# Differential attention: third and fourth score unit together, behind the second turned group and its values

## The diff under test

In TensorE's slot the score unit 2 moves from ahead of turned group 1 and the values of group 0 to behind them, so that it stands directly ahead of unit 3. The values of group 1 move from behind unit 4 to ahead of it. No other engine's order changes, and no work is added or left out.

```diff
                 df_scores(s, 1)
                 df_turn(s - 2, 0)
                 df_values((s - 2) * N_GR + 0 - 1)
-                df_scores(s, 2)
                 df_turn(s - 2, 1)
                 df_values((s - 2) * N_GR + 1 - 1)
+                df_scores(s, 2)
                 df_scores(s, 3)
                 df_turn(s - 2, 2)
+                df_values((s - 2) * N_GR + 2 - 1)
                 df_scores(s, 4)
-                df_values((s - 2) * N_GR + 2 - 1)
                 df_turn(s - 2, 3)
                 df_values((s - 2) * N_GR + 3 - 1)
```

## The program it belongs to

```python
def _diff_attention(q, k, v, lam, lambda_init, g_subln):
    ...
    def block(args):
        qb, t0 = args
        sc = jnp.einsum('bqhmd,bkhmd->bhmqk', qb, k).astype(jnp.float32) * scale
        ...
        allowed = key_chunk[None, :] <= q_chunk[:, None]
        p = jax.nn.softmax(jnp.where(allowed, sc, -jnp.inf), axis=-1)
        a = p[:, :, 0] - lam * p[:, :, 1]
        return jnp.einsum('bhqk,bkhe->bqhe', a.astype(v.dtype), v)
    ...
    return _rmsnorm(o, g_subln) * (1.0 - lambda_init)
```

## The kernel as it stood

| | |
|---|---|
| time, median of 3 | 1851.63 us (1850.29 to 1851.78) |
| the profiled execution | 1848.36 us, span 1846.6 us |
| TensorE busy over the span | 1774.1 us (96%) |
| VectorE busy | 1233.3 us (67%) |
| ScalarE busy | 1040.7 us (56%) |
| GpSimd busy | 666.8 us (36%) |
| score units (line 829), first and last start | 1308.5 and 1630.2 us |

### One profiled run, no edit

One profiled execution on the slowest core, in us unless ns is written; L12 is line 12 of the kernel. 1 busy time (PEld: TensorE's weight loads), 2 busy tenths in 40 slices (PEclk: granted clock), 3 DMA queues, 4 the chain that ended last, 5 costly groups with the idle time before them and its releaser, 6 DMA issues.

```text
span 1846.6 us, 34070 instructions
## 1 busy us (share of the span) xinstructions
PE 1774.1 (96%) x11424; PEld 1520.2 (82%) x11424; DVE 1233.3 (67%) x2608; ACT 1040.7 (56%) x2314; POOL 666.8 (36%) x627
## 2 busy tenths in 40 slices
PE   6999999899999999999999999999799999999998
PEld 5999999878888888888888887777577667778886
DVE  7712888757777787877787854344577777755553
ACT  6421112257667676767676743344599999962221
POOL 0000000045555555555555621112257666750000
PEclk9999999999999999999999999999699999999999
DMA  7433223221212121212212113323731432136532
GB/s 226 119 74 113 69 68 113 70 49 33 52 28 54 28 60 28 51 28 51 47 33 51 32 48 115 112 87 111 155 75 46 88 73 50 35 113 228 179 133 76
DMA packets 128049, 147.91 MB, mean 80 GB/s; under 512 B 83536, under 2 KB 92368, under 8 KB 126544
## 3 DMA queue, kind: packets, MB, share of 16 engines
q1 hardware_dynamic: 126304, 140.91, 27.6%
q0 software_dynamic: 1648, 5.77, 1.1%
HBM read 87.92 MB, written 41.94 MB: 70 GB/s over the span
## 4 chain that ended last, share of the span: by engine, by line
PE 75%; DVE 8%; ACT 8%; issue 4%; POOL 3%; DMA 1%; SPq 0%; ACTq 0%; POOLq 0%; DVEq 0%
PE ps L701 10%; PE ps L687 6%; PE ps L657 6%; PE ps L658 5%; PE ps L659 5%; PE ps L640 4%; PE ps L642 4%; PE ps L641 4%; PE ps L899 3%; PE ps L901 3%; PE ps L900 3%; ACT p L1181 3%; PE ps L675 3%; PE ps L676 3%; PE ps L868 3%
## 5 line engine op out<-in xcount | busy, mean ns | idle before, releaser
L1681 POOL TENSOR_TENSOR ring_r<-ring,sp_hi 128x512 fp32r<-128x512 f32 (+1 forms) x320 | 360.7, 1127 | 281.0 <-DVE sp_hi L1442 281.0
L701 PEld LDWEIGHTS ps<-v,ring 128*128 128x128 f32 x2176 | 285.7, 191 | 22.8 <-issue 4.1
L701 PE MATMUL ps<-v,ring 128*128 128x65 f32 x2176 | 279.9, 268 | 0.2 <-DVE acc L1459 0.2
L1070 ACT ACTIVATE ring<-ps 128x512 f32<-128x512 f32 (+1 forms) x320 | 171.3, 535 | 184.1 <-PE ps L676 106.7
L640 PE MATMUL ps<-w_hl,ht_hi 128*128 128x256 f32 x768 | 212.9, 277 | 0.7 <-DVE w_hl L1284 0.6
L641 PE MATMUL ps<-w_hl,ht_hi 128*128 128x256 f32 x768 | 212.6, 277 | 0.0
L642 PE MATMUL ps<-w_hl,ht_lo 128*128 128x256 f32 x768 | 212.6, 277 | 0.0
L657 PE MATMUL ps<-ht_hi,w_hl 128*128 128x512 f32 x448 | 203.2, 454 | 1.8 <-ACT kq L1088 0.9
L1727 POOL TENSOR_TENSOR p<-p 128x1024 f32<-128x1024 f32 (+4 forms) x96 | 165.4, 1735 | 105.1 <-ACT p L1190 105.0
L1553 DVE TENSOR_REDUCE small<-ps 128x1 f32<-128x1024 f32 (+4 forms) x192 | 168.9, 906 | 50.0 <-PE ps L829 50.0
L1439 DVE SCALAR_TENSOR_TENSOR ring<-ring,ps 128x512 f32<-128x512 f32 (+1 forms) x320 | 191.4, 598 | 11.6 <-ACT ring L1075 8.8
(11 more groups left out here) (201 smaller groups left out, 3768.7 us busy)
## 6 DMA issues: line engine op xcount, KB each, us to landing
xb<-in_x SPq DMA_DIRECT2D x16, 512.0 KB, 3.9
gate_scr<-ring SPq DMA_DIRECT2D x64, 128.0 KB, 1.8
sb_s<-sb_q SPq DMA_DIRECT2D x64, 128.0 KB, 2.2
sb_q<-sb_q SPq DMA_DIRECT2D x32, 256.0 KB, 3.0
cs<-rot_scr SPq DMA_DIRECT2D x32, 256.0 KB, 4.2
gb<-gate_scr SPq DMA_DIRECT2D x16, 512.0 KB, 3.6
yb<-y_scr SPq DMA_DIRECT2D x16, 512.0 KB, 4.4
xr<-in_x SPq DMA_DIRECT2D x16, 512.0 KB, 4.2
```

The lines of the kernel that those rows point to most:

```text
L701: mm = pe.matmul(ps[:, 4 + i % 2, j * (HD + 1):(j + 1) * (HD + 1)], ring[:, 4 + i % 2, j * P:(j + 1) * P], v1[:, kb, :], start=True, stop= ...
L1681: nc.gpsimd.tensor_tensor(ring_r[:, i % 4, j0 * P:], ring[:, i % 4, j0 * P:], sp_hi[:, i % 4, j0 * P:].bitcast(F32), ALU.subtract).then_in ...
```

## On the chip

The kernel now needs 1.3% more time.

| | before | changed |
|---|---|---|
| time, median (runs) | 1850.96 us (4) | 1874.43 us (4) |
| lowest to highest | 1849.2 to 1851.78 | 1874.02 to 1874.83 |
| ratio, 95% interval | | 1.0128 (1.0116 to 1.014) |
| span of the profiled execution | 1846.6 us | 1872.7 us |

The change costs 23.5 us. From here on a turned group is called turn 0, 1, ..., the exponential of unit j is exponential j, and the joined minimum is what VectorE's short reduce (line 1557) leaves for the exponentials.

A forecast was written before the change was run, and what follows sets the result against it. The prediction took ScalarE and TensorE as almost equally full, so that only stage order counts. It summed 1851.6 + 5.5 - 1.5 = 1855.6 us and predicted 1855.5 us, range 1848 to 1864.

The forecast's parts named there:

- when unit 2 ends: TensorE: unit 2 would end near 1454.05 instead of 1452.6 us, so VectorE's reduce of it starts 0.4 us later.
- what a late reduce costs: ScalarE: late exponentials mostly hidden except at wide units; 0.15 to 0.2 us a slot on average, 5 to 6 us.
- Unit 4 behind the values of group 1: VectorE: unit 4's reduce ends near 1457.4 us, its exponential 0.3 to 0.4 us late, instead of unit 2's delay.
- What was to come back: TensorE: values cover some of its 11.7 us of waits for buffers freed by exponentials, giving 1 to 2 us back.
- The route to 1846.5 us: Rival: TensorE is tighter, delayed reduces stay hidden, covering half of 11.7 us of waits saves some 5 us; faster 0.20.

## Looking back

### Why the prediction had the way right and the size wrong

The prediction was 1855.5 us, about 4 us slower than the kernel before. Measured were 1874.43 us against 1850.96 us, 23.5 us slower. Unit j is here the block of scores of `df_scores(s, j)` in the diff, turn g the group of `df_turn(s - 2, g)`, and the values of group g are the `df_values` that use it. VectorE reduces a unit to its minimum and joins two such parts; exponential j is ScalarE's of unit j. A slot is one pass of the loop over s, of 32; k, from 0 to 7, is its number within a head. Times of a place in a slot are means of 29 slots.

**The main cause.** Unit 2 now comes so late that its exponential has to wait, and ScalarE, busy for 298.6 of the 322 us of the stage before, stands idle ahead of it. The path to that exponential is a ring through the stage: ScalarE's copy of turn 0, turn 1 on TensorE, behind it (before the change) VectorE's copy of turn 1 or (now) the values of group 0 and unit 2 on TensorE, VectorE's reduce of unit 2 and the join, exponential 2 on ScalarE, and then ScalarE's remaining work of the slot up to the next copy of turn 0. Before the change unit 2 stood ahead of turn 1, outside this ring: VectorE's reduce of it began directly behind VectorE's copy of turn 1, 1.40 us after unit 2 was done. Moved behind turn 1 and the values of group 0, unit 2 uses up these 1.40 us and more. Its reduce starts 0.87 us later in a slot (5.37 us instead of 4.50), and exponential 2 starts 0.82 us later. In the last 24 slots ScalarE was idle ahead of exponential 2 for 15.6 us instead of 0.4, was as busy as before (234.1 us against 233.2), and these slots took 14.6 us more. With TensorE's order untouched and only that reduce held back until unit 3 was done (5.31 us), the kernel took 1873.4 us, 21.7 us more than before. A late reduce of unit 2 is therefore enough for nearly the whole loss.

**The step that failed: when unit 2 ends.** The prediction said that turn 1 and the values of group 0 "move up by its 0.73 us", so that unit 2 ends where the values ended before, and the reduce starts 0.4 us late. They hardly moved up. Turn 1 needs the PSUM bank of turn 0, so it waits for ScalarE's copy of it, and that copy stands behind the exponential of unit 5 of the slot before. Unit 2 had covered this wait. Bare, TensorE stands idle 0.63 us between the values of the last group and turn 1; turn 1 starts 2.97 us into the slot instead of 3.12, and the values end only 0.10 us earlier. So unit 2 comes on top of that chain almost in full, and 0.87 us of lateness took the place of 0.4. The rows that the prediction chose held no row of that copy.

**The second step that failed: what a late reduce costs.** For a reduce 0.4 us late the prediction put 5 to 6 us. With TensorE untouched and the reduce held back only until the values of group 0 were done, 0.34 us late, the kernel took 1856.15 us against 1850.33 us, 5.8 us more. The total agrees, but in part by luck. It was to come from the slots of k = 6, 7 and 0, the rest being hidden, as "elsewhere ScalarE is busy long enough to hide most of it". In that run the slots of k = 2 and 4 lost most (0.36 and 0.41 us), that of k = 6 0.03 us, and k = 6, 7 and 0 together a third of the whole. The price doesn't stay in proportion either: 0.34 us of lateness cost 5.8 us, 17 us for each us; 0.81 us cost 21.7 us, 27 for each. A part of the first tenths is absorbed, later ones aren't: from the first of these to the second, 0.47 us more in each of 32 slots is 15 us, and the time rose by 15.9.

**The exposed wait by itself is not the main cause at full clock.** With unit 2 between turn 1 and the values, TensorE waited for ScalarE's copies 16.1 us in the stage, against 5.7 before, and the reduce of unit 2 was not late, as unit 2 was still done 0.47 us ahead of it. The kernel took 1861.39 us, 9.7 us more than before; in the last 24 slots, with TensorE's clock fully granted, it lost 0.13 us a slot, where the whole change loses 0.61.

**The early slots stay open.** In the profile of the kernel with unit 2 between turn 1 and the values 5.9 us were lost in the first seven slots, in that of the changed kernel 7.5 us, where seven slots at 0.61 us would be 4.3. From 1300 to 1384 us the mean granted clock was 0.73 and 0.75 of full speed in these two, against 0.83 before. That the clock is why the early slots lose more is likely but was not tried, and it isn't the main cause: the 14.6 us of the last 24 slots were lost at full clock. The costs of the single parts don't add up, 9.7 and 21.7 us being more than the 23.5 us of the whole; that idle times of one part hide in the other's would explain it, and no run shows it.

**What became of the exposed wait when it was taken away.** With the changed order on TensorE and ScalarE's copies of turn 0 and of the finished values ahead of the exponential of unit 5, the reduce of unit 2 started at 4.90 us instead of 5.37, and the loss fell from 23.5 to 17.9 us. That part of unit 2's lateness came from the wait is shown; a full price for it is not, as ScalarE in this kernel waits 13.7 us for turn 0 (1.6 before).

**Unit 4 behind the values of group 1.** The prediction let it delay its exponential in the wide slots (k = 6 and 7) by 0.3 to 0.4 us. This half of the change alone took 1853.24 us against 1851.71 us, ratio 1.0008 (0.9998 to 1.0018), which can't be told from nothing. Its trace shows the delay where it was expected, 0.24 and 0.22 us a slot in the last 24 slots, about 1.5 us in all. In the whole change it does not show: ScalarE never waits ahead of exponential 4, which by then is late with exponential 2.

**What was to come back did not.** The prediction counted 1 to 2 us back from TensorE's waits for buffers that exponentials free. Ahead of units 2 and 4 such waits did go, 2.1 us of them. But ahead of unit 5 they rose from 4.0 to 9.9 us, as the exponentials are later and so are the buffers, and in total they went from 11.7 us to 15.0. The route to 1846.5 us, with the late reduces staying under ScalarE's other work, is refuted by the held-back reduce.

**Why the copy came so late.** The Trainium skill, "PSUM — Partial Sum Buffer", section "Engine vs sequencer instructions", has ScalarE's and VectorE's queues as strictly first in, first out, and matmuls in program order. The trace agrees for ScalarE: in a slot of the changed kernel turn 0 is done at 1551.73 us, and ScalarE's copy of it starts only at 1552.97, 0.09 us after the start of the read that ends the exponential ahead of it.

### What to carry to other kernels

A block that is moved away leaves bare what it covered. Before moving one, look at what the next instruction in line waits for, and add the wait to the time at which everything behind it starts. See too what the moved block's consumer waits for today, and so how long the block has in hand: unit 2 had 1.40 us, as its reduce stood behind another copy. Then follow that consumer round to the next slot: if the path returns to where it began and holds an engine that is busy for nearly the whole stage (here 298.6 of 322 us), count lateness of the consumer beyond the first tenths of a microsecond in full, times the number of slots. Here the first 0.34 us of it cost 5.8 us and the next 0.47 us 15.9 us. The engine with the longest new wait isn't the cause: here TensorE's waits changed places from kernel to kernel, while ScalarE's wait for VectorE's minimum (21.6, 27.5, 43.5 and 41.7 us; ahead of exponential 2 alone 2.0, 8.2, 24.4 and 21.6) went roughly with the time (+0, +5.8, +21.7 and +23.5 us) in the kernel before, with the reduce held back for the values, with it held back for unit 3, and in the changed kernel. It is no measure of everything: with unit 2 between turn 1 and the values it grew by 1.0 us only, and the time by 9.7.

### What the runs showed that was not expected

Putting a short copy ahead of a long operation on ScalarE did not free time: with its copy of turn 0 moved ahead of the exponential of unit 5 ScalarE waited 13.6 us for that turn (1.6 us before), and only 5.6 of the 23.5 us came back when its copy of the finished values was moved too. The 0.14 to 0.15 us from the end of ScalarE's copy to the start of the next turn on TensorE is the same in all 29 slots of the changed kernel; a spread as small as this is how a wait that ends last in every slot looks in a timeline. In the kernel before, the same distance lies between 0.14 and 0.67 us.
